# First block's remaining turns by block transposes and DMA moves, small TensorE products gathered in groups, two PSUM banks for linear attention's output

### Which function is being tuned?

```python
h = rms_norm(x, norm1_w[l])
proj = h @ w_in[l]                        # q_a k_a v_a | q_g k_g v_g r_g | a_down | b_gate c_gate u_conv | merge
o_a = moba_attention(q_a, k_a, v_a)       # 8 heads of 128; one block of 256, so plain causal attention with ALiBi
br_a = o_a.reshape(B_, S, ATTN_WIDTH) @ w_br_attn[l]
z = (a_down @ gla_w_up[l]).astype(f32) + gla_b[l].astype(f32)
log_a = jax.nn.log_sigmoid(z) / GLA_GATE_TAU
o_g = gla_attention(q_g, k_g, v_g, log_a) # 4 heads, chunks of 64 tokens with a carried state
o_g = o_g * lax.rsqrt(jnp.mean(o_g * o_g, axis=-1, keepdims=True) + RMS_EPS) * gla_norm_w[l]
br_b = (o_g.reshape(B_, S, GLA_VAL_WIDTH) * jax.nn.silu(r_g)) @ w_br_gla[l]
y_c = b_gate * short_conv(c_gate * u_conv, conv_w[l])      # causal, 3 taps
br_c = y_c @ w_br_conv[l]
mixed = g[:, :, 0] * br_a + g[:, :, 1] * br_b + g[:, :, 2] * br_c      # g = sigmoid(merge)
x = x + mixed @ w_out[l]
x = x + (jax.nn.silu(h2 @ w_ffn_gate[l]) * (h2 @ w_ffn_up[l])) @ w_ffn_down[l]
```

### What was edited?

The convolution branch's two inputs, the first attention's queries and keys and linear attention's output are no longer transposed on TensorE: VectorE transposes blocks and the SyncE queue moves them, ten moves more, eight of them three chunks apart. The decay product's four visits become one, the SSM input's four two, and the SSM output's four one. Linear attention's output for the two token halves goes to two PSUM banks, with both attention products ahead of the three state products. The last turn behind each output projection starts one step later.

```diff
+        for name, at, slots in (("cu", R + 80 * K, self.YH), ("b_gate", R + 84 * K, self.YL)):
+            for p in range(2):
+                self.BLOCKS.append(sb(f"{name}_blocks{p}", [P, TT * PANEL], at + 8 * K * p)[:, :])
+                self.PARTS.append((None, slots[:, 4 * p:4 * p + 4, :].bitcast(F32)))
+        self.BLOCKS[1:3], self.PARTS[1:3] = self.BLOCKS[2:0:-1], self.PARTS[2:0:-1]
+        for name, at, slots in (("q", R, self.QT), ("k", R + 8 * K, self.KT)):
+            for p in range(2):
+                at = at + 4 * K * p if (name, p) != ("k", 1) else R + 80 * K
+                self.BLOCKS.append(sb(f"{name}_blocks{p}", [P, TT * PANEL], at)[:, :])
+                self.PARTS.append((None, slots[:, 4 * p:4 * p + 4, :]))
+        for p in range(2):
+            self.BLOCKS.append(self.TA[:, p, 0:BW])
+            self.PARTS.append(part(self.GHI, self.GLO, p))
...
-        blocks_in = {pan.chunk0 + len(pan.chunks) + 5: n for n, pan in enumerate(turned)}
+        blocks_in = {plan.qkv[0].chunk0 + 6 + 3 * n: n for n in range(8)}
+        blocks_in |= {plan.merge[0][2][0].chunk0 + 8 + 3 * n: 8 + n for n in range(2)}
+        blocks_in |= {pan.chunk0 + len(pan.chunks) + 5: 10 + n for n, pan in enumerate(turned)}
...
     def move_blocks(self, n):
         self.sp.wait_ge(self.ev["blocks_turned"], n + 1)
         blocks = self.m.BLOCKS[n].rearrange("p (c j q) -> p j c q", j=4, q=32)
+        if n:
+            self.sp.wait_ge(self.ev["loaded_blocks"], 16 * 16 * n)
+        if n == 4:
+            self.sp.wait_ge(self.ev["adown_done"], 1)
...
-        side = Side(self.conv_branch(), self.a_down())
+        side = Side(self.a_down())
         for pan in plan.qkv:
             self.panel(pan, X, side)
         side.finish()
-        side = Side(self.attention1())
+        side = Side(self.pause(8), self.attention1())
         for pan in plan.gla:
             self.panel(pan, X, side)
         side.finish()
@@ -588,17 +605,18 @@
         side.finish()
         for gate, branch in plan.merge[1]:
             self.panel(gate, X, side)
-            pe.wait_ge(ev["turned_lo"], self.turns)
+            pe.wait_ge(ev["parts_lo"], 2)
             self.panel(branch, (m.GHI, m.GLO), side)
+        pe.wait_ge(ev["convT_lo"], 4)
...
@@ -732,6 +750,7 @@
             if rows:
                 pe.wait_ge(ev["rows_applied"], TT * (p + 1))
             else:
+                yield
                 for t in range(TT):
                     pe.wait_ge(*pan.evac[t])
             yield from self.turn_x(p)
@@ -766,29 +785,6 @@
             self.panel(up, X, side)
             side.finish()
 
-    def conv_branch(self):
-        pe, ev, m = self.pe, self.ev, self.m
-        yield
-        yield
-        for pan in self.plan.bcu:
-            for t in range(TT):
-                pe.wait_ge(*pan.evac[t])
-        pe.wait_ge(ev["cu_ready"], 2)
-        for kp in range(4):
-            i0, i1 = (2 * kp) % 4, (2 * kp + 1) % 4
-            b0, b1 = self.bank(i0), self.bank(i1)
-            for k in range(2):
-                for t in range(TT):
-                    o = slice(k * S + t * P, k * S + (t + 1) * P)
-                    f = (2 * kp + k) * P
-                    self.tr(b0[:, o], m.TA[:, t, BW + f:BW + f + P])
-                    inst = self.tr(b1[:, o], m.TA[:, t, f:f + P])
-            inst.then_inc(ev["conv_turned"])
-            self.free(i0, "conv_y", kp + 1)
-            self.free(i1, "bgate_copied", kp + 1)
-            for _ in range(3):
-                yield
-
     def a_down(self):
         pe, ev, m = self.pe, self.ev, self.m
         yield
@@ -800,8 +796,6 @@
                     k = first + g
                     inst = pe.matmul(ps[32 * g:32 * g + 32, 0:S], m.WAD[:, k, :], x[:, k, :].bitcast(F32),
                                      start=first == 0 and x is m.XH, stop=k >= KD - 4 and x is m.XL)
-            if first < KD - 4:
-                yield
         inst.then_inc(ev["adown_done"])
         self.free(0, "adt_ready", 1)
         yield
@@ -851,21 +845,10 @@
 
     def attention1(self):
         pe, ev, m = self.pe, self.ev, self.m
-        for pan in self.plan.qkv:
+        pe.wait_ge(ev["loaded_blocks"], 16 * 16 * 8)
+        for pan in self.plan.qkv[4:]:
             for t in range(TT):
                 pe.wait_ge(*pan.evac[t])
-        for first in (0, BW):
-            for kp in range(4):
-                ps = self.bank(kp)
-                self.four(ps, lambda k, t: m.TB[:, t, first + k * P:first + (k + 1) * P],
-                          2 * kp).then_inc(ev["qk_turned"])
-                n = (2 if first else 0) + kp // 2 + 1
-                self.free(kp, "qkT_dve" if kp % 2 else "qkT_act", n)
-                if kp % 2:
-                    yield
-                    yield
-        pe.wait_ge(ev["qkT_act"], 4)
-        pe.wait_ge(ev["qkT_dve"], 4)
         yield from self.attention(
             HEADS, lambda h: (m.QT[:, h, :], m.KT[:, h, :]),
             lambda h: [m.TB[:, t, 2 * BW + h * DH:2 * BW + (h + 1) * DH] for t in range(TT)], m.PR, m.PT)
@@ -928,19 +911,17 @@
             b3 = self.bank(3)
             pe.wait_ge(ev["at_ready"], h + 1)
             pe.wait_ge(ev["state_ready"], h + 1)
+            outs = [b3[:, 0:256], self.bank(2)[:, 0:256]]
             for t in range(TT):
-                o = b3[:, t * 256:(t + 1) * 256]
-                pe.matmul(o, m.AT[:, t, :], TOK[:, t, hv], start=True, stop=True)
-                for n in (2 * t, 2 * t + 1):
-                    if n:
-                        r = slice(64 * (n % 2), 64 * (n % 2) + 64)
-                        inst = pe.matmul(o[r, :], m.QIN[:, 64 * n:64 * n + 64], m.ST[:, n - 1, :],
-                                         start=False, stop=True, skip_group_check=True)
+                pe.matmul(outs[t], m.AT[:, t, :], TOK[:, t, hv], start=True, stop=True)
+            for n in (1, 2, 3):
+                r = slice(64 * (n % 2), 64 * (n % 2) + 64)
+                inst = pe.matmul(outs[n // 2][r, :], m.QIN[:, 64 * n:64 * n + 64], m.ST[:, n - 1, :],
+                                 start=False, stop=True, skip_group_check=True)
             inst.then_inc(ev["gla_out"])
+            self.free(2, "og_ready", h + 1)
             self.free(3, "og_ready", h + 1)
             yield
-        pe.wait_ge(ev["og_ready"], GH)
-        yield from self.turn(lambda k, t: TOK[:, t, 1024 + k * P:1024 + (k + 1) * P], 8)
 
     def ssm_setup(self):
         pe, ev, m = self.pe, self.ev, self.m
@@ -1016,7 +997,9 @@
                         if u % 2 and c and w:
                             inst.then_inc(ev["bu_done"])
                             self.free(j, "states_in", 4 * (u // 2) + j + 1)
-            yield
+            if u % 2:
+                yield
+                yield
 
     def ssm_output(self):
         pe, ev, m = self.pe, self.ev, self.m
@@ -2082,34 +2061,41 @@
             dve.tensor_tensor(TOK[:, t, BW:2 * BW], TOK[:, t, BW:2 * BW], TOK[:, t, 2 * BW:3 * BW],
                               ALU.mult).then_inc(ev["cu_ready"])
         yield
-        yield
-        for kp in range(4):
-            b0 = m.SIDE[:, (2 * kp) % 4, :]
+        dve.wait_ge(ev["cu_ready"], 2)
+        for p in range(2):
+            for first in (BW, 0):
+                self.turn_blocks(TOK[:, :, first + p * PANEL:first + (p + 1) * PANEL])
+                yield
+        for kp, steps in enumerate((8, 0, 7, 0)):
+            for _ in range(steps):
+                yield
             tap = lambda j, k: m.V1[:, 66 + j * 8 + 2 * kp + k:67 + j * 8 + 2 * kp + k]
-            dve.wait_ge(ev["conv_turned"], kp + 1)
+            k2 = slice(2 * kp, 2 * kp + 2)
+            cu, gate = m.YH[:, k2, :].bitcast(F32), m.YL[:, k2, :].bitcast(F32)
+            dve.wait_ge(ev["loaded_blocks"], 16 * 16 * (2 * (kp // 2) + 2))
             for k in range(2):
-                self.mark(dve.tensor_scalar(acc[:, k, :], b0[:, k * S:(k + 1) * S], tap(2, k), None, ALU.mult))
+                self.mark(dve.tensor_scalar(acc[:, k, :], cu[:, k, :], tap(2, k), None, ALU.mult))
             yield
             for j in (1, 0):
                 s = 2 - j
                 self.settle()
                 for k in range(2):
-                    self.mark(dve.scalar_tensor_tensor(
-                        out=acc[:, k, s:S], in0=b0[:, k * S:(k + 1) * S - s], scalar=tap(j, k),
-                        in1=acc[:, k, s:S], op0=ALU.mult, op1=ALU.add))
+                    self.mark(dve.scalar_tensor_tensor(out=acc[:, k, s:S], in0=cu[:, k, 0:S - s], scalar=tap(j, k),
+                                                       in1=acc[:, k, s:S], op0=ALU.mult, op1=ALU.add))
             self.settle()
-            dve.wait_ge(ev["bgate_copied"], kp + 1)
-            dve.tensor_tensor(m.CUT[:, :, :], acc[:, :, :], m.BT[:, :, :], ALU.mult).then_inc(ev["conv_y"])
+            dve.tensor_tensor(m.CUT[:, :, :], acc[:, :, :], gate, ALU.mult).then_inc(ev["conv_y"])
+            yield
+            yield
```

(119 more changed lines are left out.)

### What does the profiler show before the change?

One profiled execution on the slowest core, in us unless ns is written; L12 is line 12 of the kernel. 1 busy time (PEld: TensorE's weight loads), 2 busy tenths in 40 slices (PEclk: granted clock), 3 DMA queues, 4 the chain that ended last, 5 costly groups with the idle time before them and its releaser, 6 DMA issues.

```text
span 2847.6 us, 32263 instructions
## 1 busy us (share of the span) xinstructions
PE 2833.6 (100%) x13112; PEld 2330.3 (82%) x13112; DVE 1679.1 (59%) x1839; ACT 1316.8 (46%) x1589; POOL 189.5 (7%) x221
## 2 busy tenths in 40 slices
PE   9999999999999999999999999999999999999998
PEld 8878887788888888888888888777888888888886
DVE  5464555555566555555585557665766676676444
ACT  5444445444445444444454455444554444444443
POOL 0000000000000000000000019920100000000000
PEclk9999999999999999999999999999999999999999
DMA  7545455455666566666666655554677888787563
GB/s 259 195 170 192 163 178 168 156 194 189 207 201 203 188 226 204 196 217 202 204 201 218 199 180 194 171 182 156 197 231 237 252 261 258 243 260 236 194 201 133
DMA packets 437338, 577.62 MB, mean 203 GB/s; under 512 B 167045, under 2 KB 169873, under 8 KB 437190
## 3 DMA queue, kind: packets, MB, share of 16 engines
q1 hardware_dynamic: 415488, 546.38, 58.4%
q10 hardware_dynamic: 21702, 29.18, 3.5%
HBM read 544.09 MB, written 2.10 MB: 192 GB/s over the span
## 4 chain that ended last, share of the span: by engine, by line
PE 99%; DVE 1%; ACT 0%; issue 0%; POOL 0%; ACTq 0%; POOLq 0%
PE panels L651 32%; PE panels L653 32%; PE panels L652 32%; PE side L675 1%; DVE weights_lo L1845 0%; PE side L1101 0%; PE side L937 0%; PE side L1014 0%; PE side L933 0%; PE side L922 0%; ACT weights_hi L1240 0%; PE side L801 0%; PE side L664 0%; DVE x L2017 0%; PE side L1083 0%; PE side L818 0%
## 5 line engine op out<-in xcount | busy, mean ns | idle before, releaser
L1845 DVE TENSOR_TENSOR weights_lo<-weights,weights_hi 128x1024 fp32r<-128x1024 f32 (+1 forms) x1032 | 1249.5, 1218 | 1057.4 <-ACT weights_hi L1240 1054.6
L1240 ACT ACTIVATE weights_hi<-weights 128x1024 fp32r<-128x1024 f32 (+1 forms) x1032 | 1065.0, 1036 | 1252.9 <-PE panels L653 1218.5
L651 PE MATMUL panels<-weights_hi,xT_hi 128*128 128x512 f32 (+1 forms) x2748 | 1073.6, 391 | 0.1
L652 PE MATMUL panels<-weights_lo,xT_hi 128*128 128x512 f32 (+1 forms) x2752 | 1068.0, 388 | 0.0
L653 PE MATMUL panels<-weights_hi,xT_lo 128*128 128x512 f32 (+1 forms) x2752 | 1067.9, 388 | 0.0
L651 PEld LDWEIGHTS panels<-weights_hi,xT_hi 128*128 128x128 f32 x2748 | 516.0, 188 | 114.1 <-issue 8.3
L653 PEld LDWEIGHTS panels<-weights_hi,xT_lo 128*128 128x128 f32 x2752 | 516.6, 188 | 107.4
L652 PEld LDWEIGHTS panels<-weights_lo,xT_hi 128*128 128x128 f32 x2752 | 516.8, 188 | 104.3 <-issue 0.2
L651 PE MATMUL panels<-weights_hi,hiddenT_hi 128*128 128x512 f32 x704 | 274.5, 390 | 0.0
L653 PE MATMUL panels<-weights_hi,hiddenT_lo 128*128 128x512 f32 x704 | 273.9, 389 | 0.0
L652 PE MATMUL panels<-weights_lo,hiddenT_hi 128*128 128x512 f32 x704 | 273.9, 389 | 0.0
(11 more groups left out here) (359 smaller groups left out, 1827.5 us busy)
## 6 DMA issues: line engine op xcount, KB each, us to landing
weights<-in_w_in SPq DMA_DIRECT2D x162, 1024.0 KB, 4.9
weights<-in_w_up SPq DMA_DIRECT2D x88, 1024.0 KB, 6.8
weights<-in_w_ffn_gate SPq DMA_DIRECT2D x44, 1024.0 KB, 5.1
weights<-in_w_ffn_up SPq DMA_DIRECT2D x44, 1024.0 KB, 5.4
weights<-in_w_out SPq DMA_DIRECT2D x32, 1024.0 KB, 5.4
weights<-in_w_ffn_down SPq DMA_DIRECT2D x32, 1024.0 KB, 5.1
weights<-in_w_down SPq DMA_DIRECT2D x32, 1024.0 KB, 5.0
weights<-in_w_ffn_down SPq DMA_DIRECT2D x16, 768.0 KB, 5.1
```

Of the source, the lines that this page charges most:

```text
L651: pe.matmul(acc, a, wh, start=k0 + k == 0, stop=False)
L652: pe.matmul(acc, a, wl, start=False, stop=False)
L1240: self.act.activation(self.m.HI[:, g % PIECES, 0:n], raw, ACT.Copy).then_inc(self.ev["hi_split"])
L1845: self.dve.tensor_tensor(m.LO[:, ring, 0:n], raw, m.HI[:, ring, 0:n].bitcast(F32), ALU.subtract).then_inc(self.ev["lo_split"])
```

### How long did it take before?

| | |
|---|---|
| time, median of 3 runs | 2,849.28 us (2,849.18 to 2,849.41) |
| profiled execution, its own time | 2,848.9 us |
| its span | 2,847.6 us |
| TensorE matmul busy | 2,833.6 us (100%) |
| VectorE busy | 1,679.1 us (59%) |
| ScalarE busy | 1,316.8 us (46%) |
| chain of waits | TensorE 99%, VectorE 1% |
| HBM traffic over the span | 192 GB/s |

### What was predicted before the run?

TensorE was taken to bound the kernel, busy 2,833.6 of 2,847.6 us; savings of 8.8 (transposes) + 1.4 (grouping) + 1.4 (linear attention) + 0.5 (last turns) = 12.1 us gave 2,837.2 us, range 2,834.0 to 2,842.0.

### What happened to the run time?

| | before | after |
|---|---|---|
| time, median | 2,849.23 us (2,849.13 to 2,849.41, 4 runs) | 2,835.05 us (2,834.81 to 2,835.08, 4 runs) |
| profiled execution's span | 2,847.6 us | 2,833.5 us |

A forecast was written before the change was run, and what follows sets the result against it.

The forecast's parts named there:

- The transposes: Convolution branch, queries and keys, linear attention's output: 80 transposes off TensorE, ten visits at about 0.88 us, saving 8.8 us.
- The moves: SyncE queue, also issuing weight loads: ten moves of 16 DMAs, 9.8 us each, expected to leave no wait on TensorE.
- The feared case: SyncE queue: weights 2 us late at each of ten moves, 20 us lost against 12 won, 2,857 us; slower 0.03.
- The grouping: Decay product, SSM input and SSM output on TensorE: same products in eight fewer visits, saving 1.4 us.
- fixed part: Any TensorE visit of small work: 0.09 us lost behind it and, as an estimate, as much ahead.
- Linear attention's two banks: Linear attention's output: two banks, both row halves' state products side by side, 0.3 to 0.4 us per head, 1.4 us together.
- state products side by side: Linear attention: one half's state product delays the next product 0.57 us, the other half's four together need 0.59 us.
- The later last turns: Last transposes of each output projection: starting later spares a wait of about 0.5 us.

### Why was the prediction right in direction and size, and which terms were mis-sized?

The kernel became 14.2 us faster, from 2,849.2 to 2,835.1 us; the prediction had said 12.1 us less, from four terms: transposes moved off TensorE, fewer visits of small products, linear attention's output, and later last turns. (A visit is a stretch of small work on TensorE between two of the large panel products of 128x512.)

**The transposes: right.** TensorE was busy all the time, so what it no longer does comes off the end. Ten visits of eight transposes at 0.88 us each, or 8.8 us, were forecast. The trace had 8.95 us in them, and with these transposes alone replaced by block transposes and moves the kernel took 2,840.31 us, 8.98 us below the kernel before beside it. This is the main cause of the outcome: 63% of the gain comes from 80 transposes moved off TensorE. The Trainium skill (VectorE: DVE Perf Modes, The three transpose paths) says that VectorE transposes only blocks of 32x32. This is why each turn needs DMAs behind it; the trace shows 16 for each.

**The moves cost nothing that can be measured: right.** The feared case was that eight moves of 9.8 us of issue time, one every three weight chunks, would make weights late; moves four chunks apart had left no wait, and the prediction expected three to hold too. It took three chunks as 16.4 us; 72 products at 0.227 us are 16.3. The closest moves of the kernel before start 21.8 us apart; the new ones started 15.7 to 19.9 us apart and held the queue for 10.8 to 12.3 us each, more than the 9.8 forecast. The SyncE queue had room: its wait for a free weight slot fell from 2,205 to 2,077 us, DMA share rose from 0.53 to 0.73 where the moves are, and TensorE waited for no weights there. With all else put back, replacing the transposes gave 8.98 us, where they had cost 8.95.

**The grouping: right that fewer visits save time, wrong on which visits have a fixed part and how large it is.** The prediction took a fixed part of 0.18 us for any visit and eight visits fewer: 1.4 us. The trace shows 2.5 us (decay product 1.07, SSM output 1.04, SSM input 0.41), and for seven visits, since the SSM input already had only three. A visit of products that use a part of the array has a fixed part of 0.34 to 0.36 us (0.41 in the one visit saved in the SSM input): with the decay product cut into eight visits in place of one, the kernel took 2,837.41 us, 2.36 us more for seven visits. A visit of transposes, which use the whole array as the panel products do, has one of 0.02 us by the trace: with six such visits cut into twelve, the kernel took 2,835.47 us, at most 0.4 us more. The 0.09 us that the prediction read behind a visit of transposes, and doubled, were a part of the transposes' own time; a visit of four has them too and still costs half of one of eight. The Trainium skill (TensorEngine Tiling (Array Packing), Key Properties) has it that changing the tiling mode drains TensorE. The traces agree: the distance between starts is 0.32 us in place of 0.23 ahead of the part-array products, and 0.55 in place of 0.43 behind them.

**Linear attention's two banks: right in size, with a part of the reason wrong.** 1.4 us were forecast, and the four visits went from 9.72 to 8.31 us. The prediction's reasons were the separate PSUM banks and state products side by side. A visit has two attention products (whole array) and three state products (half of its columns); two of the three start within 0.01 us of each other before the change as after it, so this brought nothing new. In the new order both attention products come first. With one bank and the new order, which changes the computation, the kernel took 2,834.83 us, so the banks bring no time; with two banks and the old order it took 2,836.58 us, 1.53 us more. The order alone brings it, as TensorE leaves its whole array and returns once in a visit and not twice. That an estimate made from banks met 1.4 us is in part luck. By the Trainium skill (PSUM — Partial Sum Buffer, Terms) a product that opens an accumulation clears the marks of what is written for the whole bank, in the partitions that it writes, so that a later product overwrites there and does not add. By that rule the second bank is what lets both attention products stand first; no time measured here can show it.

**The later last turns: mis-sized.** 0.5 us were forecast, from the wait that the trace names (0.6 us for two). They brought 1.02 us in the trace, 0.51 us for each of two visits. With both started early again the kernel took 2,836.00 us, 0.95 us more than the changed kernel, or 0.67 us more by the kernel before beside each; the times alone do not rule out the 0.6 us, and the trace of that kernel does, with 1.39 us a visit for 0.89. The wait of 0.32 us is counted from where the last product is shown as ended, 0.39 us behind its start, while the next one ordinarily starts after 0.23: this overlap of 0.16 us is lost too.

So the sum was 2.1 us short, within the range: 0.2 us in the transposes, 1.1 in the grouping, 0.5 in the last turns; the rest, 0.3 us, is not assigned.

### What carries over to other kernels?

Where TensorE is the bound, count for each visit of small work the distance between the panel products around it, not busy times or named waits: that account gave 13.9 of 14.1 us here. Gather products that use a part of the array and put them in an order with few changes between whole and part; transposes over the whole array can be cut and placed freely. Before more work is put on the DMA queue, its own wait for free buffers says how much room there is.

### What did the runs show of the hardware that was not expected?

- Leaving the whole array and returning costs 0.34 to 0.41 us: 0.34 and 0.36 a visit for products of 128*32, 0.35 a head for 128*64 and, by the one visit saved in the SSM input, 0.41 for 32*128.
- Linear attention's products into one PSUM bank run no slower than into two: 2,834.83 and 2,835.05 us.
- Cutting a visit of eight 128x128 transposes in two costs 0.02 us in the trace (0.89 us, then twice 0.45).
- A wait of TensorE that the trace puts at 0.32 us cost 0.48 us by the distance between starts.
